# GpSimd's panel differences around the second norm: two waits added, one of VectorE's panels moved

**Profile.** One profiled execution on the slowest core, in us unless ns is written; L12 is line 12 of the kernel. 1 busy time (PEld: TensorE's weight loads), 2 busy tenths in 40 slices (PEclk: granted clock), 3 DMA queues, 4 the chain that ended last, 5 costly groups with the idle time before them and its releaser, 6 DMA issues.

```text
span 415.1 us, 5166 instructions; the slowest of 8 cores (402.1 to 415.1 us)
## 1 busy us (share of the span) xinstructions
PE 370.0 (89%) x1868; PEld 323.1 (78%) x1868; DVE 284.6 (69%) x372; ACT 192.1 (46%) x300; POOL 215.4 (52%) x278
## 2 busy tenths in 40 slices
PE   4999998294799999999999999789399999999993
PEld 4886997293698998987999988668288888888882
DVE  3796990269999955836511134979957889889963
ACT  5877153210001564273411134765557566666632
POOL 6999998899415540143300010379524555666660
PEclk9888888576688678889999999998678888888887
DMA  7994000000341230173200095276546999999911
GB/s 191 275 277 164 35 2 0 1 2 2 92 163 52 65 138 2 55 248 119 89 0 2 0 274 221 90 283 218 182 149 206 317 321 313 326 323 314 325 40 52
DMA packets 18414, 61.51 MB, mean 148 GB/s; under 512 B 2120, under 2 KB 4168, under 8 KB 18132
## 3 DMA queue, kind: packets, MB, share of 16 engines
q1 hardware_dynamic: 18388, 61.18, 45.4%
HBM read 60.62 MB, written 0.55 MB: 147 GB/s over the span
## 4 chain that ended last, share of the span: by engine, by line
PE 61%; POOL 23%; DVE 9%; issue 4%; ACT 2%; DMA 0%; DVEq 0%; POOLq 0%; ACTq 0%
PE ps L1327 19%; PE ps L1328 18%; PE ps L1329 17%; POOL e L1166 6%; POOL wp L1166 4%; POOL ya L1166 4%; POOL sp L1166 3%; PE ps L1519 2%; PE ps L1506 2%; POOL scr L1166 2%; POOL pwb L1239 2%; DVE hn L746 1%; POOL pw L1166 1%; DVE zz L881 1%; DVE hn L1116 1%
## 5 line engine op out<-in xcount | busy, mean ns | idle before, releaser
L1166 POOL TENSOR_TENSOR split_a<-panel_raw,split_a 128x1024 fp32r<-128x1024 f32 x12 | 33.0, 2759 | 45.9 <-ACT split_a L598 45.9
L1166 POOL TENSOR_TENSOR k_lo<-kf,k_hi 128x512 fp32r<-128x512 f32 (+2 forms) x11 | 14.6, 1326 | 80.0 <-ACT k_hi L508 80.0
L1327 PE MATMUL ps<-op_hi,kw_hi 128*128 128x512 f32 (+2 forms) x96 | 38.7, 403 | 9.4 <-POOL kw_lo L1166 8.7
L1327 PE MATMUL ps<-slot_hi,op_hi 128*128 128x384 f32 (+1 forms) x120 | 43.0, 358 | 0.0
L1328 PE MATMUL ps<-slot_lo,op_hi 128*128 128x384 f32 (+1 forms) x120 | 42.4, 353 | 0.0
L1329 PE MATMUL ps<-slot_hi,op_lo 128*128 128x384 f32 (+1 forms) x120 | 42.3, 352 | 0.0
L746 DVE TENSOR_TENSOR split_a<-panel_raw,split_a 128x1024 fp32r<-128x1024 f32 x20 | 36.3, 1824 | 4.7 <-ACT split_a L598 4.6
L1328 PE MATMUL ps<-op_lo,kw_hi 128*128 128x512 f32 (+2 forms) x96 | 37.3, 389 | 0.0
L1329 PE MATMUL ps<-op_hi,kw_lo 128*128 128x512 f32 (+2 forms) x96 | 37.1, 386 | 0.0
L598 ACT ACTIVATE split_a<-panel_raw 128x1024 fp32r<-128x1024 f32 x32 | 32.6, 1053 | 1.2 <-DMA panel_raw<-w_panels 1.2
L1327 PEld LDWEIGHTS ps<-op_hi,kw_hi 128*128 128x128 f32 x96 | 20.7, 216 | 12.4 <-POOL kw_lo L1166 9.0
(11 more groups left out here) (314 smaller groups left out, 1101.9 us busy)
## 6 DMA issues: line engine op xcount, KB each, us to landing
panel_raw<-w_panels SPq DMA_DIRECT2D x56, 512.0 KB, 6.3
raw_h<-w_panels SPq DMA_DIRECT2D x9, 512.0 KB, 6.5
raw_e<-w_panels SPq DMA_DIRECT2D x9, 512.0 KB, 6.5
xt<-x_t SPq DMA_DIRECT2D x8, 512.0 KB, 12.5
kw_raw<-w_k SPq DMA_DIRECT2D x6, 512.0 KB, 3.4
fb<-cum_scratch SPq DMA_DIRECT2D x6, 512.0 KB, 4.8
slot_raw<-w_vd SPq DMA_DIRECT2D x1, 1560.0 KB, 24.4
qw_raw<-w_q SPq DMA_DIRECT2D x1, 1536.0 KB, 23.2
```

What stands on the lines that cost most here:

```text
L1166: return pool.tensor_tensor(out, a, b, op)
L1327: pe.matmul(out, w_hi, x_hi, start=first, stop=False)
```

**Starting point.**

| | us |
|---|---|
| median of 3 runs | 411.69 (411.68 to 411.80) |
| profiled execution, span of its slowest core (6) | 415.1 |
| the other cores in it | 402.1 to 413.7 |
| TensorE busy on core 6 | 370.0 (89%) |
| VectorE busy | 284.6 (69%) |
| GpSimd busy | 215.4 (52%) |
| ScalarE busy | 192.1 (46%) |
| DMA | 61.51 MB, mean 148 GB/s |

**Reference program.**

```python
h = rms_norm(x, g_pre_mix)
u_ssm, qkv_dsa, qkv_fox, f_logit = split(h @ w_in)
mixed = concat([rms_norm(y_ssm, gm), rms_norm(y_dsa, gm), rms_norm(y_fox, gm)])
x = x + rms_norm(mixed @ w_out, g_post_mix)
h = rms_norm(x, g_pre_ffn)
gate, up = split(h @ w_gate_up, 2)
x = x + rms_norm((silu(gate) * up) @ w_down, g_post_ffn)
```

**Patch.** Four edits. VectorE no longer makes panel 3 behind the second last head (before the first `mixed_low`); it makes it next to panel 5, behind `head_out(10)` and ahead of `head_out(11)`. GpSimd waits for `att_scaled` 2 before panel 7 (before: behind panel 7, before `xo_g` and panel 10), and waits for `hn_done` 2 before panel 12, so that 12, 13, 14 and all later ones stand behind the second half of `hn`.

```diff
@@ -1062,8 +1062,6 @@
-                if n == PAIRS - 1:
-                    panels_low(2, 4)
@@ -1087,7 +1085,7 @@
             probs_low(UNITS - 1)
             head_out(UNITS - 2)
-            panels_low(4, 6)
+            panels_low(2, 6)
             head_out(UNITS - 1)
@@ -1310,11 +1308,16 @@
             for i in POOL_LOW:
+                if i == FIRST_POOL[4]:
+
+                    pool.wait_ge(att_scaled, 2)
                 if i == FIRST_POOL[5]:
 
-                    pool.wait_ge(att_scaled, 2)
                     pool.wait_ge(tail_rows_in, 48)
                     tt(xo_g[:], xo[:], ffn_row[:], ALU.mult).then_inc(xo_gained, 1)
+                if i == FIRST_POOL[6]:
+
+                    pool.wait_ge(hn_done, 2)
                 pool.wait_ge(panel_high, i + 1)
```

**Outcome.**

| | before | after |
|---|---|---|
| median, us | 411.58 (411.09 to 411.80, 6 runs) | 412.75 (412.45 to 413.00, 6 runs) |
| profiled execution, slowest core | 415.1 | 410.6 |
| granted clock of that core, mean | 0.830 | 0.889 |

The account below looks back on a forecast made before the run. TensorE (61% of the span) bounds the kernel through its last stall, before part 2 of gate and up. -0.28 + 1.5 gave +1.2, or +2.1 on other cores; +1.4 on 411.69 gave 413.1, range 409.9 to 414.7.

Parts of the forecast that it names:

- Turns between the engines: GpSimd and VectorE block each other on two-operand SBUF instructions and alternate: the one that waited goes next.
- rivals in which VectorE keeps its turn: VectorE runs `xu` halves and panel 15 together after panel 12: 408.0, or 405.8 if panel 5 precedes 6; chance 0.12.
- Part 1 and part 2: End of attention: moving panel 3 costs 2.30 us at head 11; holding panel 7 frees L364 and gains 1.59.
- H: End of the first `hn` half on VectorE, 292.60 before; forecast 0.71 us later.
- That the hold of 7 saves nothing in the first `hn` half: Holding panel 7 leaves GpSimd three long instructions there, so that half's wait (2.13 us) isn't removed.
- Part 3: Panels 12 to 14 held behind `hn_done`: 4.0 us gained at first, 0.28 left after `xu` and panel 15 wait.
- part 2 at H + 11.13: Start of TensorE's part 2 of gate and up, which waits for the second `h_lo`; forecast H + 11.04.
- part 0 at H + 2.13: Start of TensorE's part 0 of gate and up; forecast H + 2.2 in place of H + 6.17.
- Part 4, the clock: New TensorE idle gap of 3.0 to 5.0 us before gate and up's third part; then 4 us at 0.50, cost 1.5.
- The sum, and which core sets the total: -0.28 + 1.5 = +1.2 on the profiled core, +2.1 on a core like core 0; +1.4 taken.
- Stalls behind part 2: TensorE in the later chunks: a stall again past 310 was counted out, with nothing in the sum.
- The residual norm: GpSimd's panel 16 may hold its first statistic until H + 12.6; nothing was counted for it.

Follow-up runs that it names:

- e1: Kernel before with only VectorE's panel 3 moved next to panel 5: 130.1 to 131.7 us, head 10 to TensorE's end at full clock, 128.9 to 129.8 before.
- e2: Kernel before with only GpSimd's hold ahead of panel 7: 136.6 and 137.7 us, head 10 to TensorE's end at 0.81, 135.5 to 136.2 before.
- e5: The changed kernel run again: median 421.6 us against 417.2 for the kernel before, at unlike clocks; 137.2 to 137.5 from head 10 to TensorE's end at 0.81.
- e9: Changed kernel with 16 rounds of dummy products between parts 1 and 2 of gate and up: 136.3 to 136.4 us, head 10 to TensorE's end at 0.81.
- e3: Kernel before with only GpSimd's hold ahead of panel 12, on `hn_done`: 135.3 to 136.3 us, head 10 to TensorE's end at 0.81, 135.5 to 136.2 before.
- e7: Changed kernel with VectorE's panel 15 behind the second low part of `h`: 136.3 to 136.4 us, head 10 to TensorE's end at 0.81.
- e10: Kernel before plus one GpSimd wait for `x2_done` ahead of panel 12: head 10 to TensorE's end 130.1 to 130.2 us at 0.81, 128.0 to 128.9 at full clock.
- e6: Changed kernel with 8 rounds of dummy products between parts 1 and 2 of gate and up: 137.4 us, head 10 to TensorE's end at 0.81.

**Why the prediction was right, and where its steps missed.**

The forecast was 413.1 us, +1.4, slower; measured is 412.75, +1.17 by the medians.

- **Turns between the engines**: held. Panel 6 went between panels 3 and 5 on all cores (e1 alone, and the change); the `xu` halves and panel 15 each waited for one GpSimd panel. Both rivals in which VectorE keeps its turn fall, on every core of every run that has these instructions in a row. The Trainium skill ("SBUF — State Buffer", section "SBUF: two separate sides") has it that the engine that starts first holds the shared pair for its whole instruction and the other fully blocks. That much the rows bear out (GpSimd's 5.17 and 2.79 us beside VectorE's 5.19 and 3.37). When both have more to do, they take it in turns, one instruction each.
- **Part 1 and part 2**: head 11 2.30 later, forecast 2.30; L364 0.22; H 0.71 later on core 6 (0.6 to 0.7 on the others), forecast 0.71. The split into 2.30 and 1.59 was right only for cores where head 11 is early. As e1 and e2 show, the norm's end hung on panel 7 before. The move alone costs 0.95, and with the move in, the hold of panel 7 gives back 0.3 (H 21.25 against 20.95). Without the move it ends the attention norm 0.5 to 1.6 earlier, by how late head 11 is.
- **That the hold of 7 saves nothing in the first `hn` half**: held (2.13 before and after).
- **Part 3**: part 2 at H + 11.13, forecast 11.04; part 0 at H + 2.13, forecast 2.2; the second low part ends at H + 11.08, forecast 10.98.
- **Part 4, the clock**: the mechanism held, a size was off. Forecast was 4 us at 0.50 and 1.5 us. After, it was 3.0 to 3.4 us on seven cores of eight, by the forecast's own factor 1.2 to 1.3 us (3.4 x 0.38), and one core kept its clock. In e5 the stretch was 2.9 to 3.7 us on the four cores at 0.81, which makes 1.1 to 1.4, and filling the gap gave back as much (e9). The gap was 2.7 to 5.5, forecast 3.0 to 5.0. In e3, with the same gap, the stretch at 0.50 was 5.4 to 6.0 us on seven cores of eight, so the length is not fixed by the gap alone; what decides it isn't settled here.
- **The sum, and which core sets the total**: at 0.81, e5's cores take 1.0 to 1.3 us more than before's cores 6 and 7, where the sum said 1.2, and 1.7 to 2.0 more than before's cores 0 and 1, where it said 2.1. The +1.4 was a choice between those two, without a reason to tell which core would be the slowest, and the clocks of the total are not known on both sides. That the total came within 0.3 us of it is in part luck.
- **Stalls behind part 2**: missed. The sum had nothing there, and a TensorE that stalls again past 310 was counted out. That holds at 0.81 only; on before's four cores at full clock it was idle for 4.2 to 5.0 us behind part 2. At full clock part of any shift, gain or loss, is taken up by the stalls of the later chunks.
- **The residual norm**: its first addition (L349) was blocked for 1.71 us by panel 16, as weighed. It delayed nothing on core 6, where the silu waited for TensorE. On cores that kept their clock the first silu came at H + 15.65, however early TensorE was (e7 at H + 15.67 with part 2 1.9 earlier), so there it was the later of the two; TensorE had the next chunk to do meanwhile.

**What to carry to other kernels.**

Before holding one of two engines that block each other, list what the other has queued behind the point where the hold ends: the held work comes back in one block, and each instruction there waits one turn. Set the end of the hold behind the last two-operand SBUF instruction on the critical path (here `x2_done`, not `hn_done`), and don't queue a movable panel ahead of one that TensorE waits for. A gap that moved past the start of a product stage took the clock with it on most cores here, so early work in front of a new gap can cost more than it gives.

**What was not expected.**

- An instruction on 128x1 numbers waits for a whole panel as a large one does: L349 took 2.19 us in e2 and 2.32 in e7, against 0.15 free.
- Four cores at 0.81 and four at full clock ran one program side by side (0.81 against 1.00 from part 2 on; on the first die cores 0 and 1 had 0.81, cores 2 and 3 full clock): 135.5 to 136.2 against 128.9 to 129.8 for the same stretch. A gain of 5.5 us at one clock was one of about 1 at the other (e10), so the worth of the version depends on the clock that a chip grants.
- TensorE kept its clock behind idle gaps of 1.0 to 1.6 us in each case (e6 and e7, eight cores) and lost it behind gaps of 2.7 to 5.5 in 19 cases of 21 of the change, e5 and e6, and on all eight cores of e3 (3.6 to 4.9). In e7 one gap of 3.59 us kept it and gaps of 3.02 lost it, so there is no sharp limit in these runs.
